# VectorE makes the U remainders of the routed tiles straight from PSUM, in place of GpSimd

## What was changed

GpSimd's `remainder` and ScalarE's copy into `uraw` go, and so does the semaphore `ul_up`. Every remainder is now made by VectorE from the banks, in two halves. In the loop over the heads it stands at four fixed places of VectorE's program: tile 2 of the head after the first half of the top 16 of 128, tile 3 after the second half, tile 0 of the next group after the top 16 of 256, tile 1 of the next group after the picked indices. The seven tiles after the heads stand between the routing's last step and the gates' sum. `usel[3]`, which shared memory with `uraw`, gets memory of its own, and GpSimd's gathers no longer wait for the last remainder.

```diff
-    def evacuate(self, act, i, s, late):
+    def evacuate(self, act, i, s):
         act.wait_ge(self.a_up, START + 4 * i + (s - 1))
         for h in range(2):
             act.wait_ge(self.turned, START + 8 * i + 2 * s + h + 1)
             act.activation(self.uh[s % 2][:, 4 * h:4 * h + 4, :],
                            self.banks[2 + h][:, :].rearrange("p (k e) -> p k e", k=4), ACT.Copy)\
                 .then_inc(self.uh_up, 1)
-            if late:
-                continue
-            if h == 0:
-                act.wait_ge(self.ul_up, START + 4 * i + s)
-            act.activation(self.uraw[:, 4 * h:4 * h + 4, :],
-                           self.banks[2 + h][:, :].rearrange("p (k e) -> p k e", k=4), ACT.Copy)\
-                .then_inc(self.bank_out, 1)
-
-    def remainder(self, pool, i, s):
-        pool.wait_ge(self.bank_out, START + 8 * i + 2 * s + 2)
-        pool.wait_ge(self.uh_up, START + 8 * i + 2 * s + 2)
-        pool.wait_ge(self.a_up, START + 4 * i + (s - 1))
-        pool.tensor_tensor(self.ul[s % 2][:, :, :], self.uraw[:, :, :], self.uh[s % 2][:, :, :].bitcast(F32),
-                           ALU.subtract).then_inc(self.ul_up, 1)
-
-    def late_remainder(self, dve, i, s):
+
+    def remainder(self, dve, i, s):
...
-            with pool.Fori(0, SPREAD) as i:
-                for s in range(4):
-                    scores.remainder(pool, i, s)
-            scores.remainder(pool, SPREAD, 0)
...
-            pool.wait_ge(scores.ul_up, START + 4 * SPREAD + 1)
...
             dve.wait_ge(iota_up, START + 1)
+            scores.remainder(dve, 0, 0)
+            scores.remainder(dve, 0, 1)
             with dve.Fori(0, HEADS // 2) as g:
...
-                    best16([st[:, u, :] for u in range(8)], [st2[:, u, :] for u in range(8)], sv, si, 8)
+                    spare = [st2[:, u, :] for u in range(8)]
+                    first8([st[:, u, :] for u in range(8)], spare, sv, si, 8)
+                    scores.remainder(dve, h, 2)
+                    second8(spare, sv, si, 8)
+                    scores.remainder(dve, h, 3)
...
-                    best16(flat[0], flat[1], fv, fp, NT)
+                    first8(flat[0], flat[1], fv, fp, NT)
+                    second8(flat[1], fv, fp, NT)
+                    scores.remainder(dve, h + 1, 0)
...
                     emit_pick(dve, step, cand, cand2, sif, IS, JS, h)
                     dve.sem_inc(picked, 1)
+                    scores.remainder(dve, h + 1, 1)
...
             dve.memset(ysel[:, :], 0.0).then_inc(sel.y_up, 1)
+            for i, s in ((0, 2), (0, 3), (1, 0), (1, 1), (1, 2), (1, 3), (2, 0)):
+                scores.remainder(dve, ROUTED + i, s)
             dve.wait_ge(exp_up, START + 1)
```

More of the change, by code:

```diff
@@ L156, in hybrid_layer @@
         urows = [keep(f"urows{s}", [P, D]) for s in range(4)]
-        uraw = keep("uraw", [P, KD, P])
         uh = [keep(f"uh{s}", [P, KD, P], F32R) for s in range(2)]
@@ L161, in hybrid_layer @@
         htok = keep("htok", [P, D])
-        usel = [keep(f"usel{k}", [P, D]) for k in range(3)] + [uraw[:, :, :].rearrange("p k e -> p (k e)")]
+        usel = [keep(f"usel{k}", [P, D]) for k in range(4)]
         vsel = [keep(f"vsel{k}", [P, D]) for k in range(4)]
@@ L1267, with __init__ @@
 class ExpertScores:
-    def __init__(self, sem, banks, ident, hh, hl, peer_u, urows, uraw, uh, ul, act_out, scored):
+    def __init__(self, sem, banks, ident, hh, hl, peer_u, urows, uh, ul, act_out, scored):
         self.banks, self.ident, self.hh, self.hl = banks, ident, hh, hl
-        self.u, self.uraw, self.uh, self.ul, self.out, self.scored = urows, uraw, uh, ul, act_out, scored
+        self.u, self.uh, self.ul, self.out, self.scored = urows, uh, ul, act_out, scored
         self.u_in = [sem(f"u_in{s}") for s in range(4)]
         self.a_sent = [sem(f"a_sent{s}") for s in range(4)]
-        self.turned, self.uh_up, self.bank_out, self.ul_up, self.a_up, self.gelu_up = (
-            sem(n) for n in ("turned", "uh_up", "bank_out", "ul_up", "a_up", "gelu_up"))
+        self.turned, self.uh_up, self.bank_out, self.a_up, self.gelu_up = (
+            sem(n) for n in ("turned", "uh_up", "bank_out", "a_up", "gelu_up"))
         self.src = expert_rows(peer_u)
@@ L1297, in turn, with product @@
             last.then_inc(self.turned, 1)
-    def product(self, pe, i, s, late, part=None):
+    def product(self, pe, i, s, part=None):
         bank, uh, ul = self.banks[s % 2][:, 0:TD], self.uh[s % 2], self.ul[s % 2]
@@ L1308, in product @@
             if n == 2 * KD:
-                if late:
[L1310 to L1313, removed]
+                pe.wait_ge(self.bank_out, START + 8 * i + 2 * s + 2)
             u, k, h = steps[n]
@@ L1419, in emit_experts @@
     (peer_wq, peer_subkeys, peer_u, peer_v, ln2_g, ln2_b, ident, h2, hh, hl, gates, scored, x1_kept, gt2, out, acc,
-     wq, sk, urows, uraw, uh, ul, act_out) = (
+     wq, sk, urows, uh, ul, act_out) = (
         v[n] for n in ("peer_wq", "peer_subkeys", "peer_u", "peer_v", "ln2_g", "ln2_b", "ident", "h2", "hh", "hl",
-                       "gates", "scored", "x1_kept", "gt2", "out", "acc", "wq", "sk", "urows", "uraw", "uh", "ul",
+                       "gates", "scored", "x1_kept", "gt2", "out", "acc", "wq", "sk", "urows", "uh", "ul",
                        "act_out"))
@@ L1472, in emit_experts @@
                  .rearrange("p (j t) -> p j t", t=TB) for b in range(2)]
-        scores = ExpertScores(sem, banks, ident, hh, hl, peer_u, urows, uraw, uh, ul, act_out, scored)
+        scores = ExpertScores(sem, banks, ident, hh, hl, peer_u, urows, uh, ul, act_out, scored)
         sel = Picked(nc, sem, v["bare"], peer_u, peer_v, htok, usel, vsel, picks, shares, dots, gel, wsel, ysel)
@@ L1656, in _ @@
                     if c == 0:
-                        scores.product(pe, i, 0, False)
+                        scores.product(pe, i, 0)
                 for s in range(1, 4):
                     following(i, s)
-                    scores.product(pe, i, s, False)
+                    scores.product(pe, i, s)
             with pe.Fori(ROUTED, SPREAD) as i:
@@ L1678, in _ @@
                         if len(steps_of(s)) == 2:
-                            scores.product(pe, i, s, True, j)
+                            scores.product(pe, i, s, j)
                         else:
-                            scores.product(pe, i, s, True)
+                            scores.product(pe, i, s)
                         n = STEPS * (i - SPREAD) + q
@@ L1696, in _ @@
                     following(LAST, s)
-                scores.product(pe, LAST, s, True)
+                scores.product(pe, LAST, s)
             def tokens(s, t, first, stop):
@@ L1739, in _, with following @@
         def _(act):
-            def following(i, s, late):
+            def following(i, s):
                 if s < 3:
-                    scores.evacuate(act, i, s + 1, late)
+                    scores.evacuate(act, i, s + 1)
                 else:
-                    scores.evacuate(act, i + 1, 0, late)
-            scores.evacuate(act, 0, 0, False)
+                    scores.evacuate(act, i + 1, 0)
+            scores.evacuate(act, 0, 0)
             for j in range(2):
@@ L1755, in _ @@
                     act.activation(skT[c][:, :], banks[6][:, c * P:(c + 1) * P], ACT.Copy).then_inc(k_out, 1)
-                following(i, 0, False)
+                following(i, 0)
                 for c in range(2):
@@ L1764, in _ @@
                 for s in range(1, 4):
-                    following(i, s, False)
+                    following(i, s)
                     scores.gelu(act, i, s)
@@ L1780, in _ @@
                     for s in range(4):
-                        following(i, s, True)
+                        following(i, s)
                         if s == 2:
@@ L1804, in _ @@
                 if s < 3:
-                    following(LAST, s, True)
+                    following(LAST, s)
                 rounded(0, s)
@@ L1836, in settled, with first8 @@
                     dve.tensor_copy(gatepost[:, :], iota16[:, 0:1])
-                def best16(src, spare, vals, places, n):
+                def first8(src, spare, vals, places, n):
                     for u in range(n):
@@ L1847, in best16, with second8 @@
                     settled(last)
+                def second8(spare, vals, places, n):
                     for u in range(n):
@@ L1915, in following @@
                 if s < 3:
-                    scores.late_remainder(dve, i, s + 1)
+                    scores.remainder(dve, i, s + 1)
                 else:
-                    scores.late_remainder(dve, i + 1, 0)
+                    scores.remainder(dve, i + 1, 0)
             with dve.Fori(SPREAD, CLEAR) as i:
```

## The computation

```python
q = (hf @ wq).reshape(T, PEER_HEADS, 2, PEER_HALF)          # T = 512 tokens, 8 heads
s = jnp.einsum('thcd,hcnd->thcn', q, subkeys)
sv, si = lax.top_k(s, PEER_TOPK)                            # 16 of 128, per token, head and half
cand = sv[:, :, 0, :, None] + sv[:, :, 1, None, :]
cidx = si[:, :, 0, :, None] * PEER_NKEYS + si[:, :, 1, None, :]
fv, fpos = lax.top_k(cand.reshape(T, PEER_HEADS, 256), PEER_TOPK)
fidx = jnp.take_along_axis(cidx.reshape(T, PEER_HEADS, 256), fpos, axis=-1)
gates = jax.nn.softmax(fv, axis=-1)
...
u = jnp.take(U, ic, axis=0)
act = jax.nn.gelu(jnp.einsum('chkd,cd->chk', u, xc), approximate=False)
vv = jnp.take(V, ic, axis=0)
return jnp.einsum('chk,chkd->cd', gc * act, vv)
```

## Where the time went without the edit

| what | before |
|---|---|
| time, median of 3 | 2102.42 us |
| the profiled execution's own time; its span | 2104.01 us; 2102.3 us |
| TensorE matmul, busy | 1918.7 us (91%) |
| VectorE, busy | 1428.1 us (68%) |
| ScalarE, busy | 734.1 us (35%) |
| GpSimd, busy | 550.0 us (26%) |
| ends of the chain that ended last: TensorE | 65% |
| granted TensorE clock, 760 to 940 us | 1.00 |
| granted TensorE clock, 1018 to 1060 us | 0.92 |

### Its profile

One profiled execution on the slowest core, in us unless ns is written; L12 is line 12 of the kernel. 1 busy time (PEld: TensorE's weight loads), 2 busy tenths in 40 slices (PEclk: granted clock), 3 DMA queues, 4 the chain that ended last, 5 costly groups with the idle time before them and its releaser, 6 DMA issues.

```text
span 2102.3 us, 33108 instructions
## 1 busy us (share of the span) xinstructions
PE 1918.7 (91%) x10322; PEld 1602.1 (76%) x10322; DVE 1428.1 (68%) x2902; ACT 734.1 (35%) x1305; POOL 550.0 (26%) x427
## 2 busy tenths in 40 slices
PE   2889896786967999999999999999989999999996
PEld 2343585685834687879999999999988888888885
DVE  4187435445244468687488888886758888888887
ACT  1221134343222343435444444443233333333331
POOL 3011332131100222223432233224513323233310
PEclk9999998998989999999999999999999999999998
DMA  7273100000051232434589889889979999999982
GB/s 262 98 233 127 41 1 1 0 0 0 0 201 42 90 126 96 132 99 133 206 294 299 298 296 301 296 301 336 389 281 414 368 347 359 355 353 348 355 316 79
DMA packets 244203, 434.82 MB, mean 207 GB/s; under 512 B 84578, under 2 KB 157636, under 8 KB 244164
## 3 DMA queue, kind: packets, MB, share of 16 engines
q1 hardware_dynamic: 207300, 300.12, 41.2%
q0 software_dynamic: 36864, 134.23, 17.5%
HBM read 379.77 MB, written 54.53 MB: 207 GB/s over the span
## 4 chain that ended last, share of the span: by engine, by line
PE 65%; DVE 1%; DMA 1%; issue 1%; ACT 0%; SPq 0%; ACTq 0%; DVEq 0%
PE bank L1315 25%; PE bank L1706 8%; PE bank L1704 8%; PE bank L1705 8%; PE bank L1641 5%; PE bank L1295 5%; PE bank L1687 4%; DMA urows<-in_peer_u 1%; PE bank L1653 1%; DVE n_stats L1118 0%; DVE wide L2008 0%; DVE wide L2006 0%; DVE wide L1127 0%; SPq L1539 0%; SPq L1543 0%
## 5 line engine op out<-in xcount | busy, mean ns | idle before, releaser
L1315 PE MATMUL bank<-hh,uh 128*128 128x384 f32 x1024 | 358.3, 350 | 0.0
L1315 PE MATMUL bank<-hl,uh 128*128 128x384 f32 x1024 | 344.4, 336 | 0.0
L1704 PE MATMUL bank<-vh,wh 128*128 128x512 f32 x768 | 299.4, 390 | 3.1 <-DVE wl L1967 3.1
L1706 PE MATMUL bank<-vh,wl 128*128 128x512 f32 x768 | 299.5, 390 | 0.0
L1705 PE MATMUL bank<-vl,wh 128*128 128x512 f32 x768 | 299.4, 390 | 0.0
L1373 POOL DMA_INDIRECT vsel<-in_peer_v,picks x128 | 151.7, 1185 | 413.0 <-DVE gt L1399 398.7
L1800 ACT ACTIVATE vh<-vraw 128x1024 fp32r<-128x1024 f32 x128 | 135.9, 1062 | 288.4 <-PE bank L1706 270.2
L1373 POOL DMA_INDIRECT usel<-in_peer_u,picks x108 | 147.9, 1369 | 247.9 <-DVE usel L1380 234.6
L1964 DVE TENSOR_TENSOR vl<-vraw,vh 128x1024 fp32r<-128x1024 f32 x128 | 156.6, 1223 | 81.1 <-ACT vh L1800 81.0
L1315 PE MATMUL bank<-hh,ul 128*128 128x384 f32 x1024 | 198.3, 334 | 0.0
L1315 PEld LDWEIGHTS bank<-hl,uh 128*128 128x128 f32 x1024 | 194.4, 190 | 0.0
(11 more groups left out here) (314 smaller groups left out, 3096.3 us busy)
## 6 DMA issues: line engine op xcount, KB each, us to landing
urows<-in_peer_u SPq DMA_DIRECT2D x128, 512.0 KB
vraw<-in_peer_v SPq DMA_DIRECT2D x128, 512.0 KB
ada<-in_ada_w SPq DMA_DIRECT2D x12, 2048.0 KB
scored<-act_out SPq DMA_DIRECT2D x128, 192.0 KB
gates<-SS SPq DMA_DIRECT2D x16, 1536.0 KB
gtile<-gates SPq DMA_DIRECT2D x32, 768.0 KB
act_in<-scored SPq DMA_DIRECT2D x128, 192.0 KB
wt<-in_w_in SPq DMA_DIRECT2D x19, 512.0 KB
```

The costliest lines, as they stand in the source:

```text
L1315: last = pe.matmul(bank, u[:, k, :], h[:, k, :], start=(n == 0), stop=(n == 3 * KD - 1))
L1704: pe.matmul(b, wh[s][:, cols], vh[s][:, half], start=first, stop=False)
L1706: last = pe.matmul(b, wl[s][:, cols], vh[s][:, half], start=False, stop=stop)
```

## Timing with the edit

The edit cost 2.5% of the run time.

The changed kernel took 2153.81 us (median of 4 executions, 2151.2 to 2157.44) against 2101.86 us for the kernel before (median of 4 as well): 1.0251 times as long, 95% interval 1.0233 to 1.0269. It is slower by 52 us.

What follows compares the result with a forecast made beforehand. TensorE was taken as the bound. Eight heads' 31 us plus about 6 and 4.4 us after the last head made 42 us, with 2 us for the clock 2146 us; the forecast was 2148 us, range 2138 to 2168 us.

Steps and rivals of the forecast that it cites:

- TensorE bounds the stage: Over five heads TensorE was said to be busy 180.00 of 180.00 us at full clock, 36.0 us a head.
- the work taken off GpSimd and ScalarE gives nothing back: GpSimd's subtraction and ScalarE's second copy were said to hide beside TensorE, so removing them saves nothing.
- each head loses 3.9 us, 3.5 for tile 2 and 0.4 for tile 3: In each head, tile 3's turn waits 3.5 us for tile 2's remainder; tile 3's remainder comes 0.4 us late; eight heads: 31 us.
- the likeliest case: The forecast of 2148 us; its sum of 2146 us counted 2 us for the clock, only after the last head's gaps.
- a possibility that costs up to 3 us a head: If the 3.3 us gaps inside heads also lower TensorE's clock, each head loses up to 3 us more: near 2165 us.
- the last head hides nothing: After the last head, without query matmuls, waits for tile 0's and tile 1's remainders cost about 6 and 4.4 us.
- 3.9 + 6 + 4.4 us of waits and 2 us for the clock: Last head and after: 3.9 us within the head, 6 for tile 0, 4.4 for tile 1, 2 for a lowered clock.
- the earlier gathers bring nothing: After the heads: gathers may start earlier, but TensorE bounds what follows too, so no gain was counted.
- VectorE, rid of GpSimd beside it, might end its first half in time: Rival: the first half ends before tile 1's product, remainders fit everywhere, earlier gathers bring 2099 us; no separate chance given.

## Afterwards

### Why the prediction was right, and which term was too small

The main cause of the 52 us: VectorE works through its program in order, and the changed kernel puts tile 2's remainder behind 6.1 us of top-16 work that can't start before the head's scores have come, and tile 3's behind a further 4 us. TensorE can't turn the next tile before the remainder has freed the banks, so it stands idle for 3.50 us in every head, and its granted clock is lower just behind. Moving those two remainders up in VectorE's program, with no other change, brought the kernel from 2153.8 to 2116.5 us; placing those of the last head and the tiles behind it as well brought it to 2102.0 us, the time before the change.

Point by point:

- That TensorE bounds the stage and the work taken off GpSimd and ScalarE gives nothing back: right. With the remainders well placed on VectorE the time was 1.0002 times that before (0.9988 to 1.0015), not lower.
- That each head loses 3.9 us, 3.5 for tile 2 and 0.4 for tile 3: the cause was right and the size too small. A head lost 5.1 us. Tile 3's remainder never ended last in a head: tile 3's turn, which waits for tile 2's remainder, finished 4.6 us late (at 760.45 us, where tile 1's product had ended at 754.98 and a turn takes 0.87) and the product of tile 2 took 0.55 us longer, and behind them that remainder was hidden. The term left out of the likeliest case is the clock behind the gap. It was named as a possibility that costs up to 3 us a head. It did fall, to 0.56 over the 3.6 us behind the gap, and cost 0.9 us: with the gap filled by transposes that nothing reads a head took 40.14 us against 41.06. The other 4.2 us is the wait, for which 3.9 were said; with the gap filled tile 3's remainder did end last, by 0.3 us (a turn of 1.17 instead of 0.87), close to the 0.4 that were said for it. Seven heads at 5.1 us are 36 us, where 27 were summed.
- That the last head hides nothing, since no query matmuls follow: right. The last head and the two groups behind it took 16.1 us longer; 3.9 + 6 + 4.4 us of waits and 2 us for the clock, 16.3 in all, were said. VectorE's chain, from the scores to the remainder of tile 1 of the next group, set this time: TensorE came to the turn behind it 39.40 us after the eighth head's first product (990.95 to 1030.35) instead of 25.28 (955.44 to 980.72), 14.1 us late, and the slow turn and product behind it cost 2.0 more (7.03 instead of 5.05 us). Only the split of the 14.1 us came out otherwise: TensorE was idle for 3.50, 3.14 and 2.59 us, 9.2 in all, and spent the rest on turns and products that were slow behind the first two gaps, which shortened the wait that followed.
- That the earlier gathers bring nothing, as TensorE bounds what follows: right. The first gather was issued 35.5 us ahead of the end of those two groups (1032.22), where before it came 0.15 us behind it (1016.23), and from that end to the end of the span it took 1087.9 us after and 1086.2 before.
- That VectorE, rid of GpSimd beside it, might end its first half in time: it did not. That half took 6.10 us with GpSimd's subtraction running beside it and 6.10 without.

The sum said 44 us and the measured loss is 52 us, inside the range; the 8 us between them are the 1.2 us a head above, over seven heads.

The Trainium skill says on the page "Perfetto Trace Analysis" (section "Tensor Engine Instruction (MATMUL, LD_WEIGHTS)") that VectorE, ScalarE and GpSimd are strictly first in, first out. The traces agree as far as they go: when tile 2's remainder alone was moved up, tile 3's still ended its first half 12.3 us after VectorE's start on the head, as in the changed kernel, and the loss stayed (2161.2 us).

### What to carry to other kernels

When work moves to an engine that runs in order, its duration matters less than what stands ahead of it: find the latest time at which the bound engine needs the result and the earliest at which its input is there, and put it between the two. Move all of the results that share the chain, since a gap closed at one tile opened at the next. Look at the last pass of a loop by itself: there the work that hid the wait (here the next head's query matmuls) is missing, and the last head with the two groups behind it lost 16 us, where another head lost 5.1.

### What the runs showed of the hardware that was not expected

A gap of 3.50 us on TensorE cost more than its length: the granted clock was 1.00 before it and 0.56 over the 3.6 us behind it, and 1.00 throughout when the gap was filled with transposes that nothing reads. Gaps of 3.14 and 2.59 us behind the last head were followed by 0.52 and 0.63; one of 1.82 us, in the run with the two remainders moved up, by 1.00 and a product of 4.17 us, the full speed. Two of these windows (columns as above), behind the 3.14 us in the kernel after and behind the 1.82 us in that run:

```profile
1020.80:1024.00 3.20, 3.14 (x13) 3.14 (x14) 3.13 (x9) 1.19 (x2) 0.00 (x0) 0.52 0.42 146
```

```profile
989.70:993.00 3.30, 3.22 (x21) 3.05 (x22) 3.10 (x8) 1.19 (x2) 1.19 (x1) 1.00 0.28 78
```

Gaps of one length didn't cost the same: behind 3.50 us the product took 4.72 us in the second head and about 6.1 in the last (1006.56 to 1012.68). The Trainium skill says on the page "TensorE: Matmul & The Clock Gate" (section "What's actually happening") that the throttled clock is the default and activity releases it; the traces agree, by the filled gap.

GpSimd's subtraction and VectorE's work seem to have held each other up in the kernel before, in its last head. Lines of its timelines, VectorE's second comparison and GpSimd's subtraction:

```profile
983.77 3.42 DVE L1873 TENSOR_TENSOR st<-ff,iota 128x1024 f32<-128x1024 f32 x1
```

```profile
983.45 2.67 POOL L1338 TENSOR_TENSOR ul<-uraw,uh 128x1024 fp32r<-128x1024 f32 x1 [2.67 <-ACT uraw L1330]
```

The comparison, which takes 1.22 us elsewhere, took 3.42 us and ended 1.07 us after GpSimd's subtraction did (986.12). Five microseconds on it was the other way round: VectorE's product with the indices (L1407) began first, at 988.37, and took its usual 1.22 us, and GpSimd's subtraction beside it, from 988.47, took 3.38 us, where their median is 2.40. The maxima and index searches, beside which the subtraction ran in the second head, showed no delay. The Trainium skill says on the page "GPSIMD Engine Reference" (section "1. Specifications") that GpSimd shares its SBUF interfaces with VectorE and that they contend where VectorE reads two SBUF inputs; these lines agree. No run isolated it, and it moved nothing that TensorE waited for.
